# Two gate pairs computed beside the normalization, and two of its sums on GpSimd

### Which function is being tuned?

```python
h = rmsnorm(x, norm_w)                       # per token, over 4096 channels
proj = einsum('bsd,de->bse', h, w_in)        # 4096 -> 6 * 2048 + 2 * 4096
u_p, z_p, u_c, b_c, c_c, z_c, g_logit = split(proj)
y_pool = causal_multiscale_pool(u_p, pool_w, pool_scale) * silu(z_p)
y_conv = causal_gated_shortconv(u_c, b_c, c_c, conv_w, conv_b) * silu(z_c)
br = einsum('bsnc,ncd->bsnd', stack([y_pool, y_conv]), w_branch)
gates = sigmoid(g_logit.reshape(b, s, 2, d) + gate_b)
x = x + einsum('bsd,de->bse', sum(gates * br, axis=2), w_out)
return rmsnorm(x, final_norm_w)
```

### Which lines change?

Gates 0 and 1 (two pairs of output column blocks: 4 blocks, 2 token halves, 8 results of 128x512) leave the list of groups. TensorE computes them by plain products, without the recursion, from the buffer `HRAW` of each pair as soon as it is normalized: 16 matmuls for each of the 16 pairs, adding up in all eight PSUM banks. ScalarE then takes bias and sigmoid straight from PSUM into two areas, and SyncE stores them. The weights for this, `wf`, come in eight blocks that wait for x[14] and x[15]; the weights of groups 0 and 1 follow one by one in the places that `wf` leaves. GpSimd makes two of the five sums of a pair (`M5`, `M2`). The halo's statistics and `hh` are made ahead of the sum of squares, and the two halves of the statistics have a semaphore count each.

```diff
+FIRST = 2
...
-GROUPS += [("gt", _n) for _n in range(4, 29)] + [("gl", _n) for _n in (29, 30, 31)] + [("gh", _n) for _n in (29, 30, 31)]
+GROUPS += [("gt", _n) for _n in range(FIRST + 4, 29)] + [("gl", _n) for _n in (29, 30, 31)] + [("gh", _n) for _n in (29, 30, 31)]
...
             t.wait_ge(ones_set, 1)
+            t.wait_ge(hacc_made, 6)
+            t.matmul(ps[2][:, 0:HALO], ones, STGf[:, 0:HALO], start=True, stop=True).then_inc(pe_hsum, 1)
             t.wait_ge(acc_made, 32)
             for th in range(2):
-                t.matmul(ps[th][:, 0:TH], ones, SV[:, th * TH:(th + 1) * TH], start=True, stop=True)
-            t.wait_ge(hacc_made, 6)
-            t.matmul(ps[2][:, 0:HALO], ones, STGf[:, 0:HALO], start=True, stop=True).then_inc(pe_sums, 1)
+                t.matmul(ps[th][:, 0:TH], ones, SV[:, th * TH:(th + 1) * TH], start=True, stop=True).then_inc(pe_sums, 1)
+            for p in range(16):
+                if p % 2 == 0:
+                    t.wait_ge(w_in[FIRST_SEM[p // 2]], 16)
+                if p == 0:
+                    t.wait_ge(mean_made, 2)
+                    t.wait_ge(hmean_made, 1)
+                t.wait_ge(h_raw, 2 * (p + 1))
+                for ch in range(2):
+                    for col in range(4):
+                        at = p // 2 * WSLOT + p % 2 * 1024 + ch * 512 + col * 128
+                        for th in range(2):
+                            ins = t.matmul(ps[2 * col + th][:, 0:TH], WR[:, at:at + 128],
+                                           HRAW[p % 2][:, (2 * ch + th) * TH:(2 * ch + th + 1) * TH],
+                                           start=p == 0 and ch == 0, stop=p == 15 and ch == 1)
+                ins.then_inc(pe_first, 1)
...
                     if g == 0:
                         t.wait_ge(hh_made, 1)
+                        t.wait_ge(first_sig, 2)
...
+        FIRST_OUT = [0, 5, 2, 1, 3, 4, 6, 7]
...
             a.activation(out=HSQ, in_=HX, func=AF.Square).then_inc(xh_squared, 1)
+            a.wait_ge(hmean_made, 1)
+            a.activation(out=HRS[:, 16:32], in_=HRS[:, 0:16], func=AF.Sqrt).then_inc(hrs_root, 1)
...
+            a.wait_ge(h_copied, 16 * 2)
+            a.wait_ge(h_sums, 16 * 3)
+            a.wait_ge(h_pool, 16 * 2)
+            a.wait_ge(pe_first, 16)
+            for b in FIRST_OUT:
+                n, ch, th = b // 4, b // 2 % 2, b % 2
+                br, m = GATES[n]
+                a.activation(out=quadrant((PLf, WB)[n], th, ch), in_=ps[b][:, 0:TH], func=AF.Sigmoid,
+                             bias=pcol((PC_GB0, PC_GB1)[br] + m + 16 * ch)).then_inc(first_sig, 1)
...
                 if p >= 2:
                     v.wait_ge(h_copied, 2 * (p - 1))
+                    v.wait_ge(h_pool, 2 * (p - 1))
+                    v.wait_ge(h_sums, 3 * (p - 1))
+                    v.wait_ge(pe_first, p - 1)
...
-                add(tile(p, M5), a11, a12).then_inc(h_sums, 1)
...
-                add(tile(p, M2), a21, a22).then_inc(h_sums, 1)
...
+            s.wait_ge(first_sig, 8)
+            for n in range(FIRST):
+                br, m = GATES[n]
+                s.dma_start(out=gate_d[2 * m + br], in_=(PLf, WB)[n][:, 0:4 * TH]).then_inc(first_out, 16)
...
+            for i in range(8):
+                if i < 2:
+                    p.wait_ge(x_in[14 + i], 16)
+                p.dma_start(out=WR[:, i * WSLOT:(i + 1) * WSLOT], in_=wf_d[i], max_dma_last_dim=8192).then_inc(
+                    w_in[FIRST_SEM[i]], 16)
+            for i in range(16):
+                H = HRAW[i % 2]
+                a11, a21, a12, a22 = (H[:, q * TH:(q + 1) * TH] for q in range(4))
+                p.wait_ge(h_raw, 2 * (i + 1))
+                p.tensor_tensor(out=tile(i, M5), in0=a11, in1=a12, op=ALU.add).then_inc(h_pool, 1)
+                p.tensor_tensor(out=tile(i, M2), in0=a21, in1=a22, op=ALU.add).then_inc(h_pool, 1)
+                if i >= 4 and i % 2 == 0:
+                    weights_in((i - 4) // 8, RAW_ORDER[(i - 4) // 2 % 4])
+            weights_in(1, "12")
+            weights_in(1, "11")
+            p.dma_start(out=PW[:, :], in_=pw_d[0], max_dma_last_dim=8192).then_inc(pw_in, 16)
```

More of the change, by code:

```diff
@@ L292, in activations @@
                 if g == 0:
-                    t.wait_ge(h_sums, 16 * 5)
+                    t.wait_ge(h_sums, 16 * 3)
                     t.wait_ge(h_copied, 16 * 2)
+                    t.wait_ge(h_pool, 16 * 2)
                 elif kind == "br":
@@ L831, in vector_program @@
                 add(HSQ[:, 0:half], HSQ[:, 0:half], HSQ[:, half:2 * half]).then_inc(hacc_made, 1)
+            v.wait_ge(pe_hsum, 1)
+            v.tensor_scalar(out=HRS[:, 0:16], in0=ps[2][:, 0:HALO], scalar1=1.0 / D, scalar2=EPS, op0=ALU.mult,
+                            op1=ALU.add).then_inc(hmean_made, 1)
+            v.wait_ge(hrs_root, 1)
+            v.reciprocal(out=HRS[:, 32:48], in_=HRS[:, 16:32]).then_inc(hrs_made, 1)
+            v.wait_ge(prm_in, 16)
+            v.wait_ge(hrs_made, 1)
+            for c in range(32):
+                ins = v.scalar_tensor_tensor(out=hh[:, c * HALO:(c + 1) * HALO], in0=HX[:, c * HALO:(c + 1) * HALO],
+                                             scalar=pcol(PC_NORMW + c), in1=HRS[:, 32:48], op0=ALU.mult, op1=ALU.mult)
+            ins.then_inc(hh_made, 1)
             for i in range(32):
@@ L1034, in gpsimd_program, with weights_in @@
         def gpsimd_program(p):
-            for g in range(NG):
+            def weights_in(g, which):
                 kind, n = GROUPS[g]
-                cols = wcols(g)
-                for which in RAW_ORDER:
[L1039 to L1052, removed]
-                    p.dma_start(out=raw(g, which, cols), in_=src, max_dma_last_dim=8192).then_inc(
-                        w_in[4 * PLACE[g] + RAW[which]], 16)
+                block_no = {"11": 0, "12": 1, "21": 2, "22": 3}[which]
+                if kind == "br":
+                    src = wbr_d[n][block_no]
+                elif kind in ("wl", "wh", "wo"):
+                    src = wo_d[n][block_no]
+                else:
+                    src = win_d[WIN_INDEX["gt" if kind in ("gl", "gh") else kind, n]][block_no]
+                if kind in ("gl", "wl"):
+                    src = src[:, 0:1024]
+                elif kind in ("gh", "wh"):
+                    src = src[:, 1024:2048]
+                if g < 2:
+                    p.wait_ge(pe_first, 2 * (4 * g + RAW[which] + 1))
+                else:
+                    after = {"22": M7, "21": M7, "12": M6, "11": M2}[which]
+                    p.wait_ge(pe_prod, NT * BEFORE[g] + after + 1)
+                p.dma_start(out=raw(g, which, wcols(g)), in_=src, max_dma_last_dim=8192).then_inc(
+                    w_in[4 * PLACE[g] + RAW[which]], 16)
@@ L1116, in _prep_inputs @@
     win = np.stack([_blocks(wi, lo, hi, *_columns(kind, n)) for kind, n in WIN_PAIRS])
+    first = [c for n in range(FIRST) for c in _columns("gt", n)]
+    wf = np.stack([np.concatenate([wi[r * 128:(r + 1) * 128, c * 128:(c + 1) * 128]
+                                   for q in (2 * i, 2 * i + 1) for r in (q, q + 16) for c in first], axis=1)
+                   for i in range(8)])
     pw = np.ascontiguousarray(
```

75 lines of the change are left out of this document (36 added, 39 removed).

### What did one profiled run look like?

How to read it: one execution, slowest core, us unless ns; L and a number is a source line. 1 busy time by engine, 2 the same in 40 slices (tenths; PEclk the granted TensorE clock), 3 DMA queues, 4 the chain that set the end, 5 groups by cost and what they waited for, 6 DMA issues and landing times.

```text
span 3121.0 us, 39246 instructions; the slowest of 8 cores (3094.6 to 3121.0 us)
## 1 busy us (share of the span) xinstructions
PE 2805.8 (90%) x14218; PEld 1281.3 (41%) x14218; DVE 1797.8 (58%) x2453; ACT 470.3 (15%) x706; POOL 285.3 (9%) x544
## 2 busy tenths in 40 slices
PE   0099999999999999999999999999689997799990
PEld 0044444444444444444444444444234443344440
DVE  5954555554564557455443334336589996666656
ACT  4201110111101110111111111112011110111110
POOL 0000000000000000000000000011011111000000
PEclk9599999999999999999999999999899998899995
DMA  8236556565655555645666666669999999777749
GB/s 247 34 59 114 88 97 104 91 111 98 102 94 111 93 88 93 119 81 93 128 132 131 135 125 133 132 115 212 239 208 215 203 208 241 178 186 166 176 129 351
DMA packets 157945, 441.49 MB, mean 141 GB/s; under 512 B 12096, under 2 KB 67776, under 8 KB 141120
## 3 DMA queue, kind: packets, MB, share of 16 engines
q0 software_dynamic: 77760, 237.01, 48.0%
q1 hardware_dynamic: 80000, 201.98, 19.2%
HBM read 583.52 MB, written 92.41 MB: 217 GB/s over the span
## 4 chain that ended last, share of the span: by engine, by line
PE 82%; DVE 5%; SPq 5%; DMA 5%; issue 1%; ACT 0%; DVEq 0%; ACTq 0%
PE ps L324 81%; SPq L973 2%; DMA BIG<-x 1%; SPq L1002 1%; DVE PL L861 1%; SPq L931 1%; DVE BIG L528 1%; DMA gate_hold<-BIG 1%; PE ps L385 1%; DMA BIG<-gate_hold 1%; DVE BIG L914 1%; DMA mg_hold<-STG 1%; SPq L1009 1%; SPq L983 1%; DMA BIG<-mg_hold 1%
## 5 line engine op out<-in xcount | busy, mean ns | idle before, releaser
L324 PE MATMUL ps<-BIG,WR 128*128 128x512 bf16 x12544 | 2771.3, 381 | 78.2 <-DMA BIG<-ys_hold 32.1
L324 PEld LDWEIGHTS ps<-BIG,WR 128*128 128x128 bf16 x12544 | 1225.1, 98 | 1578.7 <-issue 115.2
L528 DVE TENSOR_TENSOR WR<-WR 128x2048 bf16<-128x2048 bf16 (+1 forms) x402 | 410.5, 1044 | 42.7 <-PE ps L319 42.7
L528 DVE TENSOR_TENSOR BIG<-ps,SV 128x512 f32<-128x512 f32 x300 | 199.9, 687 | 363.0 <-PE ps L324 350.4
L1053 POOL DMA_DIRECT2D WR<-win x332 | 175.3, 531 | 1869.4 <-PE ps L324 1849.6
L319 PE MATMUL ps<-hh,WR 128*128 128x16 bf16 x1536 | 261.9, 171 | 84.2 <-DVE WR L531 84.2
L531 DVE TENSOR_TENSOR WR<-WR 128x2048 bf16<-128x2048 bf16 (+1 forms) x268 | 279.1, 1041 | 0.0
L496 ACT ACTIVATE SV<-ps 128x512 f32<-128x512 f32 x134 | 80.1, 597 | 1186.3 <-PE ps L324 1068.9
L618 DVE TENSOR_TENSOR SV<-SV,ps 128x512 f32<-128x512 f32 x134 | 92.0, 686 | 285.7 <-ACT SV L520 285.6
L528 DVE TENSOR_TENSOR SV<-ps,SV 128x512 f32<-128x512 f32 x216 | 143.9, 687 | 111.4 <-PE ps L324 104.4
L626 DVE TENSOR_TENSOR SV<-SV,ps 128x512 f32<-128x512 f32 x134 | 91.9, 686 | 192.2 <-PE ps L324 192.2
(11 more groups left out here) (71 smaller groups left out, 713.3 us busy)
## 6 DMA issues: line engine op xcount, KB each, us to landing
WR<-win POOLq DMA_DIRECT2D x308, 512.0 KB, 7.5
WR<-wbr POOLq DMA_DIRECT2D x128, 256.0 KB, 8.5
BIG<-x SPq DMA_DIRECT2D x27, 1024.0 KB, 24.9
gate_hold<-BIG SPq DMA_DIRECT2D x27, 1024.0 KB, 3.9
WR<-wo POOLq DMA_DIRECT2D x52, 512.0 KB, 8.7
BIG<-gate_hold SPq DMA_DIRECT2D x16, 1024.0 KB, 15.4
ys_hold<-STG SPq DMA_DIRECT2D x16, 896.0 KB, 19.4
BIG<-ys_hold SPq DMA_DIRECT2D x14, 1024.0 KB, 19.2
```

Source lines behind the costliest of these rows:

```text
L324: ins = t.matmul(bank(g, name)[:, 0:TH], w[:, k * 128:(k + 1) * 128], operand(g, m, k), start=fresh and k == 0, stop=k == K - 1, skip_grou ...
L528: return v.tensor_tensor(out=out, in0=in0, in1=in1, op=ALU.add)
```

### How long did it take before?

| | |
|---|---|
| median of 3 runs | 3128.59 us (3127.35 to 3449.26) |
| profiled execution | 3122.81 us |
| its span, slowest core | 3121.0 us |
| spans of the 8 cores | 3094.6 to 3121.0 us |
| granted TensorE clock, mean over the span | 0.961 to 0.979 of full speed |
| TensorE busy | 2805.8 us (90%) |
| VectorE busy | 1797.8 us (58%) |
| ScalarE busy | 470.3 us (15%) |
| GpSimd busy | 285.3 us (9%) |
| first product of group 0 | 161.17 us |

### What was expected?

The prediction took a 161.17 us head, with TensorE nearly idle, and then a body that TensorE bounds. Terms -48.3 - 15.8 - 7.1 + 28.6 + 1.3 = -41.3 us took 3128.6 to 3087 us; range 3042 to 3112.

### Faster or slower?

Run time went down by 1.6%.

The changed kernel takes 3075.39 us in the median of 4 runs (3071.24 to 3080.58), the kernel before 3127.97 (3118.93 to 3449.26); the ratio is 0.984, with a 95% interval of 0.981 to 0.987. That is faster by 1.6%, inside the 2% that count as no change here; forecast were 3087 us and a range of 3042 to 3112. The profiled execution took 3071.88 us, its slowest core spans 3070.3. In a part of the executions the cores of one die have a lower clock, and for the set of experiments 1 and 2 this held for cores 0 to 3 nearly throughout, so those are told by the mean span of cores 4 to 7.

A forecast was written before the change was run, and what follows sets the result against it.

The forecast's parts named there:

- in turns: Sixteen pairs: GpSimd's adds and VectorE's instructions exclude each other, 6.05 us a pair; likeliest case, chance 0.50.
- full clock: Sixteen pairs: TensorE's matmuls take 0.216 us each, 3.45 us a pair.
- TensorE beside it: Sixteen pairs: of the 256 plain-product matmuls, all but the last pair's hide beside VectorE's work.
- Gate groups: Body: two groups of 24.17 us leave it, -48.3 us.
- Loading x: Start of the head: without weights beside it x comes sooner, last square added at 57 in place of 72.8, -15.8 us.
- Statistics: Head, from the last square to the first h: 11.3 us in place of 18.4, -7.1 us.
- The sixteen pairs: Head, VectorE's pairs of chunks with two sums on GpSimd: 96.8 us in place of 68.2, +28.6 us.
- Start of group 0: End of the head: ScalarE's table load, two sigmoids and handoffs before TensorE starts, 3.0 us, +1.3 us.
- side by side: Rival, sixteen pairs: GpSimd's adds cost VectorE nothing, 3.59 us a pair, 3050 us in all; chance 0.30.
- half clock: Rival, sixteen pairs: TensorE stays slow and sets 6.9 us a pair, 3103 us; chance 0.13 together with late x.
- GpSimd's queue: Rival, sixteen pairs: GpSimd becomes the bound through its adds, 3208 us at 5 us an add; chance 0.07.
- the 5.0 to 7.0 that I named: Sixteen pairs: the pace in us a pair outside which the prediction would be wrong.

The follow-up runs named there:

- experiments 1 and 2: Changed kernel with all five sums on VectorE (3044.8 us), with the sigmoid table loaded ahead (3058.1), with both (3039.5), against the changed kernel unedited (3058.4).
- experiment 4: Head's new order alone, no moved gates, five sums on VectorE: 0.9955 of the kernel before. Changed kernel with first weights issued beside x: last square added at 86.0 us.
- all five GpSimd experiments: Changed kernel with GpSimd's two adds moved to VectorE (4.27 us a pair), replaced by memsets (3.59), by copies (4.42), delayed (5.25), or one only (4.88).

### Why was the prediction right or wrong?

The forecast was 12 us above the median and the likeliest case came true: in turns, full clock, TensorE beside it. That the sum came so near is in part luck: its terms missed by +3.8 (x), -8.8 (pairs) and +1.4 us (start of group 0), which with the two small ones leaves -4.0. The rest of the 12 us lies in no term (see the table) and in the scatter of the runs. Step by step:

1. *Gate groups:* -48.3, measured -48.6. Their periods stayed 24.17 us.
2. *Loading x:* -15.8, measured -12.0. The cause was right (experiment 4), the size off by 4 us. I let x flow at 341 GB/s from 4.3 us. The slices show 79 and 197 GB/s in the first 8.5 us, much like before (89 and 192): that slow beginning was not the weights' doing. VectorE's own part (free at 14.5, forecast 15.0) held nothing up.
3. *Statistics:* -7.1, measured -7.2.
4. *The sixteen pairs:* +28.6, measured +19.8, the largest miss. The mechanism held: "fully in turns", and "any collision is paid in full", by all five GpSimd experiments and by the ends of the adds. What was mis-sized is the GpSimd add: 1.23 us taken, 0.95 paid, and 3.59 + 2 x 0.95 = 5.50 in place of 6.05. I had doubled ScalarE's copy (0.614). Doubling was about right, but the row was not GpSimd's: one operand cost VectorE 0.42 us, two cost it 0.95. The recorded 1.36 us look nearer to 1.23, but they hold a turn of VectorE. The rule of the Trainium skill ("SBUF — State Buffer", Who interferes with whom) holds here: adds and one-operand copies of GpSimd excluded two-operand instructions of VectorE, memsets did not (0.75 us for two subtractions beside them). The estimate of 1.12 us that I made from the Trainium skill, "GPSIMD Engine Reference", Performance versus the Vector engine, lies between the 0.95 that an add cost VectorE and the 1.15 that the one add beside an idle VectorE lasted.
5. *Start of group 0:* +1.3, measured +2.7. I let ScalarE start with VectorE's end. It waited for TensorE's last pair too, which ended 0.7 us later even at this pace, and the handoffs took 0.7 more. Not in the sum: behind the pause of 3.74 us the clock was at half or fell to it within a few matmuls on seven of the eight cores, so group 0 gained next to nothing from a TensorE that had worked before.

The rivals: side by side is excluded, half clock lasted for the first pair only, and GpSimd's queue (3.3 us of work in a 5.5 us pair, with a weight issue) was no bound. The pace lay within the 5.0 to 7.0 that I named. Group 0 at 164.5 us was 3.7 early against the sum's 168.2, by terms 2, 4 and 5 together; the pace alone would have made it 8.8.

### What carries over to other kernels?

Filling a head in which TensorE idles with work from the body pays nearly in full (45 of 48 us here), if TensorE's share of a step stays under that of the engine that sets the pace. Work that reads SBUF should not go from VectorE to GpSimd when VectorE has no idle time: a sum that costs VectorE 0.34 us itself cost it 0.95 us when GpSimd made it. Keep transfers that are needed later off the DMA engines while the ones that bound the head are under way.

### What did the runs show of the hardware that was not expected?

- GpSimd and VectorE wait for each other's whole instruction, and the recorded lengths contain the wait: the same bf16 add of GpSimd was recorded at 1.15, 1.36 and 2.13 us, yet when it met a VectorE instruction it ended 1.00 to 1.03 us behind the end of that instruction. Its price is read from what the other engine loses (0.95 us), not from its own record.
- TensorE kept the full granted clock through fifteen pairs with some 1.9 us of idle time in 5.5. Behind 3.63 to 3.74 us of idle time 4 of 48 cores ran the next 16 large matmuls at full clock, behind 2.35 to 2.46 us 11 of 16.
- The first 8.5 us of transfers ran at 79 and 197 GB/s with no weights in the queues.
